# Gate and up projections as seven half-size products, hidden rows parked in DRAM, down projection in four chunks

**Profile.** One profiled execution on the slowest core, in us unless ns is written; L12 is line 12 of the kernel. 1 busy time (PEld: TensorE's weight loads), 2 busy tenths in 40 slices (PEclk: granted clock), 3 DMA queues, 4 the chain that ended last, 5 costly groups with the idle time before them and its releaser, 6 DMA issues.

```text
span 2649.9 us, 47541 instructions
## 1 busy us (share of the span) xinstructions
PE 2531.2 (96%) x19213; PEld 2441.0 (92%) x19213; DVE 1083.4 (41%) x1846; ACT 537.2 (20%) x1114; POOL 1098.8 (41%) x867
## 2 busy tenths in 40 slices
PE   5999999999999999889988999889999999999997
PEld 4999999999999998678876899779999999999997
DVE  6332133213363375566764652545433223322323
ACT  4110011001130222644435320232211001100102
POOL 3444444444454343133333744014444444444441
PEclk8999999999999999899998999999999999999999
DMA  3111111111114111000113512351111111111112
GB/s 116 45 47 48 47 44 47 48 46 46 42 50 133 38 41 65 1 3 3 37 56 106 179 49 99 114 197 60 44 47 47 45 48 47 44 47 48 47 36 76
DMA packets 222427, 157.84 MB, mean 60 GB/s; under 512 B 11015, under 2 KB 211297, under 8 KB 221418
## 3 DMA queue, kind: packets, MB, share of 16 engines
q1 hardware_dynamic: 219114, 140.11, 17.5%
q10 hardware_dynamic: 2720, 16.09, 1.6%
q0 software_dynamic: 480, 0.05, 0.0%
HBM read 141.09 MB, written 15.12 MB: 59 GB/s over the span
## 4 chain that ended last, share of the span: by engine, by line
PE 89%; DVE 5%; issue 3%; ACT 2%; DMA 1%; SPq 0%; POOL 0%; DVEq 0%; ACTq 0%; POOLq 0%
PE bank L411 26%; PE bank L413 26%; PE bank L412 26%; PE bank L1078 1%; PE bank L1062 1%; DVE s_junk L2067 1%; PE bank L1094 1%; PE bank L1098 1%; PE bank L1048 1%; PE bank L1119 1%; PE bank L886 1%; PE bank L1109 0%; PE bank L1121 0%; DVE y_nat L2168 0%; PE bank L1132 0%
## 5 line engine op out<-in xcount | busy, mean ns | idle before, releaser
L381 POOL TENSOR_TENSOR w_hi<-raw,cst 128x512 fp32r<-128x512 f32 (+1 forms) x366 | 464.0, 1268 | 1206.0 <-PE bank L413 1072.3
L411 PE MATMUL bank<-h_hi,w_lo 128*128 128x344 f32 (+1 forms) x2856 | 915.0, 320 | 7.5 <-issue 7.5
L413 PE MATMUL bank<-h_hi,w_hi 128*128 128x344 f32 (+1 forms) x2856 | 912.6, 320 | 0.0
L412 PE MATMUL bank<-h_lo,w_hi 128*128 128x344 f32 (+1 forms) x2856 | 911.9, 319 | 0.0
L411 PEld LDWEIGHTS bank<-h_hi,w_lo 128*128 128x128 f32 (+1 forms) x2856 | 535.6, 188 | 9.8 <-issue 7.6
L413 PEld LDWEIGHTS bank<-h_hi,w_hi 128*128 128x128 f32 (+1 forms) x2856 | 535.7, 188 | 1.2
L412 PEld LDWEIGHTS bank<-h_lo,w_hi 128*128 128x128 f32 (+1 forms) x2856 | 534.6, 187 | 1.8
L386 POOL TENSOR_TENSOR w_lo<-raw,w_hi 128x512 fp32r<-128x512 f32 (+1 forms) x386 | 504.5, 1308 | 53.9 <-ACT w_hi L378 24.9
L413 PE MATMUL bank<-hid_hi,w_hi 128*128 128x344 f32 x1056 | 337.3, 319 | 0.0
L411 PE MATMUL bank<-hid_hi,w_lo 128*128 128x344 f32 x1056 | 337.1, 319 | 0.0
L412 PE MATMUL bank<-hid_lo,w_hi 128*128 128x344 f32 x1056 | 337.1, 319 | 0.0
(11 more groups left out here) (313 smaller groups left out, 2927.6 us busy)
## 6 DMA issues: line engine op xcount, KB each, us to landing
raw<-in_ffn_gate SPq DMA_DIRECT2D x88, 256.0 KB, 2.8
raw<-in_ffn_up SPq DMA_DIRECT2D x88, 256.0 KB, 2.8
raw<-in_ffn_down SPq DMA_DIRECT2D x80, 256.0 KB, 2.7
raw<-in_w_in SPq DMA_DIRECT2D x44, 256.0 KB, 2.8
cache<-in_cache_mem_k SPq DMA_DIRECT2D x8, 1024.0 KB, 4.9
cache<-in_cache_mem_v SPq DMA_DIRECT2D x8, 1024.0 KB, 5.0
x_save<-x ACTq DMA_DIRECT2D x1, 4128.0 KB, 12.5
x<-x_save ACTq DMA_DIRECT2D x8, 516.0 KB, 6.5
```

Of the source, the lines that this page charges most:

```text
L381: nc.gpsimd.tensor_tensor(w_hi[part], raw[part], cst[:, C_ONE:C_ONE + 1, 0:ph["width"]].to_broadcast([P, nk, ph["width"]]), ALU.mult)\
L411: nc.tensor.matmul(out, b, hi, start=first, stop=False)
L412: nc.tensor.matmul(out, a, lo, start=False, stop=False)
L413: m = nc.tensor.matmul(out, a, hi, start=False, stop=last)
```

**Timings so far.**

| what | value |
|---|---|
| device time, median of two runs | 2654.8 us (2653.95 to 2655.66) |
| span of the profiled execution | 2649.9 us |
| mean granted clock of TensorE, share of full speed | 0.981 |
| PE (matmul) busy | 2531.2 us (96%) |
| PEld (weight load) busy | 2441.0 us (92%) |
| DVE (VectorE) busy | 1083.4 us (41%) |
| ACT (ScalarE) busy | 537.2 us (20%) |
| POOL (GpSimd) busy | 1098.8 us (41%) |
| DMA | 157.84 MB, 60 GB/s on average |

**Computes.**

```python
def swiglu(x, w_gate, w_up, w_down):
    return ((jax.nn.silu(x @ w_gate) * (x @ w_up)) @ w_down).astype(x.dtype)

x = x + 0.5 * swiglu(rms_norm(x, ln_ffn1), ffn1_gate, ffn1_up, ffn1_down)
...                                   # token mixer, cross-attention
x = x + 0.5 * swiglu(rms_norm(x, ln_ffn2), ffn2_gate, ffn2_up, ffn2_down)
```

**Modification.** Four quarters of a pair's weights (gate and up, first and second half of D) and four quarters of the first 752 tokens' activations (two token halves of 376, first and second half of D) form a two-by-two block product, which is computed by seven products of half size (a scheme of Strassen and Winograd) in place of eight. It needs sums and differences of the weight quarters for every pair (GpSimd makes them, S1 to S4) and of the activation quarters once per network (VectorE makes them, T1 to T4). Each product is 12 matmuls of 376 columns; the last 280 tokens are multiplied as before, in two "tails" of 24 matmuls of 280 columns. Partial sums are copied out of PSUM by ScalarE ("snapshots") where a bank is to be accumulated further. All 22 pairs run in one stretch; each pair's hidden row, high and low, is stored to DRAM. Before the down projection the residual x comes back from DRAM, and the hidden rows come back in chunks of 4, 6, 6 and 6.

```diff
 TOK = [(0, 344), (344, 344), (688, 344)]
 DFF = 2816
 FT = DFF // P
-GROUPS = [8, 8, 6]
+TF = [(0, 376), (376, 376), (752, 280)]
+FA, FB = 376, 280
+CHUNKS = [4, 6, 6, 6]
...
         def ffn(n):
-            wg, wu, wd = (kview(A[f"ffn{n}_{m}"][0]) for m in ("gate", "up", "down"))
+            wd = kview(A[f"ffn{n}_down"][0])
             out, f = [], 0
-            hi, lo, gh, gl = (h_hi, h_lo, hid_hi, hid_lo) if n == 1 else (h2_hi, h2_lo, hid2_hi, hid2_lo)
-            for g in GROUPS:
-                gu = phase(f"gu{n}_{f}", 2 * g, 8,
-                           lambda s, i, f=f: ((wg, wu)[s], (i + f) * P), hi, lo)
-                total["f"] += g
-                dn = phase(f"dn{n}_{f}", 8, g,
-                           lambda s, i, f=f, g=g: (wd[:, f:f + g, :], (2 * i + s) * P), gh, gl)
-                dn["f1"] = total["f"]
-                gu["hid"] = gh, gl
-                out.append((gu, dn))
+            for j, g in enumerate(CHUNKS):
+                dn = phase(f"dn{n}_{j}", 8, g,
+                           lambda s, i, f=f, g=g: (wd[:, f:f + g, :], (2 * i + s) * P),
+                           chunk_hi[n][j], chunk_lo[n][j])
+                if j == 0:
+                    dn["peel"] = True
+                    dn["pairs"] = FT * n
+                out.append(dn)
                 f += g
             return out
 
...
-        def gu_scalar(act, ph, prev_down):
-            st = ph["u0"] % 2
-            if prev_down:
-                for j in (0, 1):
-                    act.wait_ge(mm[j], prev_down["mm1"][j])
-            hi = ph["hid"][0]
-
...
+        def fslice(t):
+            return slice(TF[t][0], TF[t][0] + TF[t][1])
+
+        PRODUCTS = {"P1": ("A11", "B11", 0), "P5": ("S1", "T1", 2), "P2": ("A12", "B21", 1), "P6": ("S2", "T2", 0),
+                    "P7": ("S3", "T3", 0), "P4": ("A22", "T4", 0), "P3": ("S4", "B22", 2)}
+        OPENS = ("P1", "P2", "P5")
+        PE_FIRST = ["P1", "P2", "ta", "tb", "P5", "P6", "P7", "P4", "P3"]
+        PE_NEXT = ["P1", "P5", "P2", "P6", "ta", "P7", "tb", "P4", "P3"]
+        DVE_FIRST = ["+C11", "C11", "ta", "tb", "+C22", "C22", "p2", "l2", "C21", "p0", "l0", "+C12", "C12", "p1", "l1"]
+        DVE_NEXT = ["+C11", "C11", "ta", "+C22", "C22", "tb", "p2", "l2", "C21", "p0", "l0", "+C12", "C12", "p1", "l1"]
+        ACT_ORDER = ["s0", "s1", "g0", "g2", "s2", "h2", "h0", "g1", "h1"]
+        POOL_FIRST = ["A11", "A12", "A21", "A22", "+S1", "S1", "+S2", "+S3", "+S4", "S2", "S3", "S4"]
+        POOL_NEXT = ["A11", "A12", "+S1", "S1", "+S2", "+S3", "+S4", "S2", "A21", "A22", "S3", "S4"]
+        HI_FIRST = ["A11", "A12", "A21", "A22", "S1", "S2", "S3", "S4"]
+        HI_NEXT = ["A11", "A12", "S1", "S2", "A21", "A22", "S3", "S4"]
+        MINUS = {"S1": ("A21", "A22", ALU.add), "S2": ("S1", "A11", ALU.subtract),
+                 "S3": ("A11", "A21", ALU.subtract), "S4": ("A12", "S2", ALU.subtract)}
+        LOADS = ("A11", "A12", "A21", "A22")
+        load_in = {"A11": S("load_gate"), "A12": S("load_gate"), "A21": S("load_up"), "A22": S("load_up")}
+
...
+        def each_pair(eng, n, body):
+            c0 = FT * (n - 1)
+            for k in range(4):
+                body((0, c0 + k))
+            with eng.Fori(2, FT // 2 - 1) as i:
+                body((i, c0))
+                body((i, c0 + 1))
+            for k in (FT - 2, FT - 1):
+                body((0, c0 + k))
+
+        STEPS = {1: [(k, t) for t in range(3) for k in range(KD)], 2: [(k, t) for k in range(KD) for t in range(3)]}
...
+        def sums_scalar(act, n):
+            xs, gain, e = stream(n)
+            q, raw_q = act_q[n], raw_t[n]
+            if n == 2:
+                xao_done(act)
+            for k in range(4):
+                nc.scalar.activation(raw_q["T3"][:, k, :], xs[:, k, fslice(1)], ACT.Copy,
+                                     scale=v_col(gain, k)).then_inc(S("t_hi"), 1)
+            act.wait_ge(S("t_raw"), 6 * n - 5)
+            nc.scalar.activation(q["T1"][0][:, :, :], raw_q["T1"][:, :, :], ACT.Copy, scale=-1.0)\
+                .then_inc(S("t_hi"), 1)
+            if n == 2:
+                operand_high(act, n, "A21", (0, FT))
+                operand_high(act, n, "A22", (0, FT))
+            act.wait_ge(S("t_raw"), 6 * n - 4)
+            nc.scalar.activation(q["T2"][0][:, :, :], raw_q["T2"][:, :, :], ACT.Copy).then_inc(S("t_hi"), 1)
+            operand_high(act, n, "S1", (0, FT * (n - 1)))
+            act.wait_ge(S("t_raw"), 6 * n - 2)
+            nc.scalar.activation(q["T3"][0][:, :, :], raw_q["T3"][:, :, :], ACT.Copy).then_inc(S("t_hi"), 1)
+            operand_high(act, n, "S2", (0, FT * (n - 1)))
+            act.wait_ge(S("t_raw"), 6 * n - 1)
+            nc.scalar.activation(q["T4"][0][:, :, :], raw_q["T4"][:, :, :], ACT.Copy).then_inc(S("t_hi"), 1)
+
+        def sums_vector(dve, n):
+            xs, gain, e = stream(n)
+            q, raw_q = act_q[n], raw_t[n]
+            STT = nc.vector.scalar_tensor_tensor
+            if n == 2:
+                xao_done(dve)
+            for k in range(4):
+                dve.wait_ge(S("t_hi"), 8 * (n - 1) + k + 1)
+                i = STT(out=raw_q["T1"][:, k, :], in0=xs[:, k, fslice(0)], scalar=v_col(gain, k),
+                        in1=raw_q["T3"][:, k, :], op0=ALU.mult, op1=ALU.subtract)
+            i.then_inc(S("t_raw"), 1)
+            dve.wait_ge(S("t_raw"), 6 * n - 5)
+            for k in range(4):
+                i = STT(out=raw_q["T2"][:, k, :], in0=xs[:, k + 4, fslice(1)], scalar=v_col(gain, k + 4),
+                        in1=raw_q["T1"][:, k, :], op0=ALU.mult, op1=ALU.add)
+            i.then_inc(S("t_raw"), 1)
+            dve.wait_ge(S("t_raw"), 6 * n - 4)
+            dve.wait_ge(S("t_hi"), 8 * n - 3)
+            STT(out=q["T1"][1][:, :, :], in0=raw_q["T1"][:, :, :], scalar=-1.0, in1=q["T1"][0][:, :, :].bitcast(F),
+                op0=ALU.mult, op1=ALU.subtract).then_inc(S("t_raw"), 1)
+            for k in range(4):
+                i = STT(out=raw_q["T3"][:, k, :], in0=xs[:, k + 4, fslice(1)], scalar=v_col(gain, k + 4),
+                        in1=raw_q["T3"][:, k, :], op0=ALU.mult, op1=ALU.subtract)
+            i.then_inc(S("t_raw"), 1)
+            for k in range(4):
+                i = STT(out=raw_q["T4"][:, k, :], in0=xs[:, k + 4, fslice(0)], scalar=v_col(gain, k + 4),
+                        in1=raw_q["T2"][:, k, :], op0=ALU.mult, op1=ALU.subtract)
+            i.then_inc(S("t_raw"), 1)
+            dve.wait_ge(S("t_raw"), 6 * n - 1)
+            dve.wait_ge(S("t_hi"), 8 * n - 2)
+            nc.vector.tensor_tensor(q["T2"][1][:, :, :], raw_q["T2"][:, :, :], q["T2"][0][:, :, :].bitcast(F),
+                                    ALU.subtract).then_inc(S("t_raw"), 1)
+
+        def sums_pool(g, n):
+            q, raw_q = act_q[n], raw_t[n]
+            for j, name in enumerate(("T3", "T4")):
+                g.wait_ge(S("t_hi"), 8 * n - 1 + j)
+                nc.gpsimd.tensor_tensor(q[name][1][:, :, :], raw_q[name][:, :, :], q[name][0][:, :, :].bitcast(F),
+                                        ALU.subtract).then_inc(S("f_pool"), 1)
...
+        def operand_high(act, n, q, c):
+            hi = operand_tiles(n, q)[0]
+            if q in ("S3", "S4"):
+                act.wait_ge(S("f_pe"), pe_n(c, "P5" if q == "S3" else "P6"))
+            elif local(n, c) > 0:
+                act.wait_ge(S("f_pe"), pe_n(back(c, 1), HELD[q]))
+            elif n == 2 and q not in ("A11", "A12"):
+                xao_done(act)
+            if q in LOADS:
+                act.wait_ge(load_in[q], times(c, 32, 32))
+            else:
+                act.wait_ge(S("f_pool"), pool_n(c, "+" + q))
+            nc.scalar.activation(hi[:, :, :], wraw[n][q][:, :, :], ACT.Copy).then_inc(S("f_hi"), 1)
+
...
+        def ffn_pool(g, n):
+            c0 = FT * (n - 1)
+            operands_pool(g, n, (0, c0))
+            sums_pool(g, n)
+
+            def period(c):
+                operand_low(g, n, "S3", c)
+                operand_low(g, n, "S4", c)
+                if local(n, c) < FT - 1:
+                    operands_pool(g, n, back(c, -1))
+            each_pair(g, n, period)
+
+
+        def ffn_loads(sp, n):
+            wg, wu = kview(A[f"ffn{n}_gate"][0]), kview(A[f"ffn{n}_up"][0])
+            c0 = FT * (n - 1)
+            KEPT = {"A11": "+S3", "A12": "+S4", "A21": "A21", "A22": "A22"}
+
+            def pair_loads(c):
+                i, k = c
+                col = (k - c0) * P if isinstance(i, int) else i * (2 * P) + (k - c0) * P
+                for j, q in enumerate(LOADS):
+                    if local(n, c) > 0:
+                        before = back(c, 1)
+                        sp.wait_ge(S("f_pool"), pool_n(before, "+S4" if opening(before) else KEPT[q]))
+                    w = (wg, wu)[j // 2]
+                    sp.dma_start(wraw[n][q][:, :, :], w[:, 4 * (j % 2):4 * (j % 2) + 4, ds(col, P)])\
+                        .then_inc(load_in[q], 16)
+            each_pair(sp, n, pair_loads)
```

(221 more changed lines are left out.)

389 lines of the change are left out of this document (297 added, 92 removed).

**Effect.** Faster: a run takes 1.1% less time than it did.

The kernel after the change took 2625.1 us (two runs, 2624.4 to 2625.9) against 2654.8: ratio 0.9891, 95% interval 0.9863 to 0.992, so 30 us faster. It lies inside the predicted range, 28 us above the predicted point. The outcome held likeliest, faster by over 2%, did not come: the gain is 1.1%, inside the 2% that had a chance of 0.37, and about half of the 58 us forecast.

A forecast was written before the change was run, and what follows sets the result against it. The prediction took TensorE to bound both networks: 2655 us, less 90 for shorter pairs, plus 30 for the two networks' openings, gives 2595, plus 2 for waits left over: 2597 us, range 2570 to 2638.

The forecast's parts named there:

- The outcome held likeliest: Whole kernel: faster by over 2%, given a chance of 0.56, against 0.37 for within 2% and 0.07 for slower.
- The pair: Each gate and up pair: columns and matmuls fall about 9%, 22.61 to about 20.6 us, saving 90 us over 44 pairs.
- GpSimd's twelve operations: In each pair, 15.9 of 20.6 us; rival: slowing beside VectorE sets 24 us a pair, 2746 us; slower had chance 0.07.
- Loads beside TensorE's work: Around the hand-overs: stores, snapshots and chunk loads lie beside TensorE's work, with no charge of their own.
- all waits left over: Whole kernel: 2 us added to the sum of 2595 us for remaining waits.
- The opening: Start of each network: P6 waits for VectorE's 20 us of sums and low parts, then three reciprocals; 15 us each, 30 in all.

**Why the prediction was right in direction and range, and where it failed.**

**Main cause.** The kernel is 30 us faster (2654.8 to 2625.1 us) because a pair of gate and up units, bound by TensorE, takes 20.59 us where it took 22.61: 2.02 us over 44 pairs, 89 us. About 60 us of it were given back in two places, the hand-overs and the openings. At the hand-overs from the products to the down projection, big reads from DRAM delay small transfers that TensorE waits for; with the residual and the chunks read in one row each, all else kept, the kernel took 2587.6 us, 37.5 less. In the openings TensorE waits for VectorE's sums of activations; with a quarter of those sums, on all the engines that take part in them, the kernel took 2599.0 us, 26.1 less.

**The pair: right.** The prediction took 9% off the 22.61 us of a pair, since columns and matmuls both fall by that much, and came to 20.6 us. The evacuations of the gate's tail lie 20.59 us apart, with TensorE busy 300 of 300 us between 2000 and 2300 us.

**GpSimd's twelve operations: right.** The prediction found about 2 us of slack in their chain and named their slowing down as the way to a slower kernel. They took 1.30 to 1.31 us each, no more than before, and no steady pair waited for them.

**Loads beside TensorE's work: wrong, and this is the step that failed.** The prediction held that the chunk loads lie beside TensorE's work, since each is issued a whole stage before its use, and charged nothing for them; 2 us stood for all waits left over. Their own arrival was indeed in time. But around each hand-over 4.1 MB of a first chunk, 4.1 MB of residual and 6.2 MB of a second chunk come in within some 65 us, and small transfers fall among them. The store of a hidden row, for which ScalarE waits before it can overwrite that row, came late (ScalarE idle for 6.6 and 4.6 us ahead of it in the last pairs), and P6 of the last pairs waited 4.2 and 2.2 us. The down weights, 128 KB each, were held up too: the first of the second network, issued at 2323.1 us, were split from 2335.6 us on, and TensorE waited 2.9, 7.4 and 7.1 us for such splits. After these gaps the clock was at 1.2 GHz (0.50 granted) for about 4 us. In all the hand-overs cost 36 us by the balance of the trace, 37.5 us by the run without the big reads. This is more than the 28 us by which the time missed the predicted 2597.

**Which of the reads.** With the residual alone cut to a row the kernel took 2606.5 us, 18.6 less, although the second chunk, alone on the other queue, still kept GpSimd waiting 11.0 and 8.7 us for weights: TensorE waited only 3.1 and 1.6 us with it. With the first chunk alone cut the time was 2620.0 us, 5.1 less and not clear of noise: the time won in the last pair was lost again to later weights, and TensorE's waits stayed at 23.5 us in all for 23.8. With the residual issued whole, but later and from ScalarE's queue, it took 2630.5 us: the first weights then came in time, but GpSimd waited 10.6 and 12.8 us for the next ones, on SyncE's queue, beside the big reads of the other queue, and VectorE for the residual. So the volume under way at that moment counts, and not the order in one queue alone. The Trainium skill, in "DMA: Bandwidth & Descriptors", section "Queues, rings and completion order", says that a DMA's semaphore increment lands only after every earlier write from that DMA engine, across its queues. The trace agrees with it, in that GpSimd waited up to 12.8 us for weights on one queue while big reads on the other were under way, but does not show that this rule rather than full DMA engines (their busy share was 0.87 to 1.10 from 2345 to 2370 us in that run) was the reason.

**The opening: right in cause, near in size by luck.** The prediction charged 30 us, for 20 us of VectorE's sums and low parts per network and three reciprocals behind them. The sums and low parts took 20.1 us in the first network and 24.4 in the second. But the pace behind the forecast, 786 ns for 344 columns, is a mean of operations of 0.56 to 1.70 us, and it fitted because GpSimd worked beside VectorE again: before GpSimd began, four sums took 2.2 us and a low part 1.73, a pace at which all would take about 12 us (an estimate from these two times); beside it they took up to 5.3 and 4.77. The opening pairs took 43.4 and 38.9 us in place of 20.6, 41 us more. Missed was, on the one side, that the two networks before the change also lost about 9 us to their start (751.2 + 749.9 us, against twice 746.1 us of pure products) and that TensorE now begins 10.3 us earlier; on the other, 3.2 us between the token mixer and the second opening. Net, 41 - 9 - 10 + 3 = 25 us: that this lies near the 30 charged is due to errors that offset each other.

**The earlier start: not foreseen.** In the kernel before, GpSimd splits the first weights from 18 to 30 us, just when VectorE makes the low parts of the first tokens, and VectorE's operations take 1.58 us in place of 0.58. After the change GpSimd waits for ScalarE's high parts of the weights, which come behind the first tokens, and VectorE runs at 0.6 us. With GpSimd's first splits merely held back in the kernel before, VectorE's operations took 0.6 us or less until the splits began and 1.6 us beside them, TensorE began at 39.1 us in place of 44.0 and the kernel took 2650.7 us, ratio 0.9984. This shows about half of the 10.3 us; the rest is not shown, since TensorE then waited 13.0 us for the splits held back. The Trainium skill, in "SBUF — State Buffer", section "Terms", says that VectorE and GpSimd arbitrate for one pair of SBUF ports and that the loser is blocked for the whole instruction. The traces agree: VectorE's operation takes on about the length of GpSimd's, 1.4 to 1.6 us.

What stays open: whether the same volume, in pieces set between the weight loads, would cost nothing; that was not tried.

**What to carry to other kernels.**

Keeping intermediates in DRAM has a price not in mean bandwidth (102 GB/s over the span here) but at the moment when several big reads come together: ask which small transfers, weights or a store that frees a buffer, fall into the same stretch, and whether the prefetch in front of them covers it. A scheme with fewer products pays by the columns saved only while the stages before and behind it stay covered: here 89 us in the steady pairs shrank to 30. And when an engine's work moves, look for who shared its time: holding GpSimd back by 15 us let VectorE run almost three times as fast in the meantime.

**What the runs showed of the hardware that was not expected.**

- Loads of 128 KB, which land in 2.2 us at the median, were split 12.5 us after their issue behind a read of 4.1 MB on their own queue, and 3.9 us after it behind a read of 0.5 MB. Beside big reads on another queue they kept GpSimd waiting too: 8.7 and 11.0 us beside 6.2 MB, 10.6 and 12.8 us beside 4.1 and 6.2 MB.
- VectorE's operation on 128x344 from SBUF takes 0.57 us alone and 1.58 to 1.60 us beside GpSimd's splits; a low part of 128x1504 took 1.73 us alone in the first opening, another, by a different instruction, 4.77 us beside GpSimd.
- TensorE's waits at one hand-over fell by 12.9 us (14.5 to 1.6) and the time by 18.6 us. Part of the rest is the clock: after each of the two gaps the products began 0.29 us apart in place of 0.16, at half clock, for about 4 us.
